# Rotary exchange by four ScalarE block copies in place of a TensorE permutation, with another opening order and another place for some scalings

### Which function is being tuned?

```python
def apply_rope(x, cos, sin):
    x1, x2, x3, x4 = jnp.split(x, 4, axis=-1)          # four blocks of 32 of the 128 head dimensions
    rot = jnp.concatenate([-x2, x1, -x4, x3], axis=-1)
    return (x * cos + rot * sin).astype(x.dtype)
...
mod = (jax.nn.silu(c) @ w_ada[l] + b_ada[l])
shift1, scale1, gate1, shift2, scale2, gate2 = jnp.split(mod, 6, axis=-1)
h = rms_norm(x, g_attn) * (1 + scale1) + shift1
proj = h @ w_in                                        # convolution 1024, then q, k, v of both attentions
a, gt = jnp.split(u_conv, 2, axis=-1)
y_conv = silu(layer_norm(depthwise_conv(a * sigmoid(gt)) + b))
x = x + gate1 * (concat([y_conv, y_g, y_w]) @ w_out)
h2 = rms_norm(x, g_mlp) * (1 + scale2) + shift2
x = x + gate2 * (square(relu(h2 @ w_mlp1)) @ w_mlp2)
```

### What was edited?

The product with `perm` is replaced by four ScalarE copies of 32 partitions each, from `zq` into `rot` in SBUF; VectorE's multiply by the sines then works in place on `rot`. The 21 small loads of vectors and sinks move from the SyncE queue to the GpSimd queue. The opening's convolution slices are loaded as one transfer of 512 contiguous columns each instead of two of 256, so that the first two banks hold the values and the last two the gates; ScalarE copies the values out of their banks and both gates are applied behind them. TensorE multiplies four units of the first quarter before it turns the small vectors. At a norm 12 tiles instead of 14 are scaled before the statistics, and the last four are scaled between the normalised tiles.

```diff
@@ SyncE and GpSimd
-            sp.dma_start(sinks[:, :, :].rearrange("p l h -> p (l h)"),
-                         t["sink"].rearrange("l h -> (l h)").partition_broadcast(P)).then_inc(sinks_in, 16)
...
-                    sp.dma_start(vrows[r:r + src.shape[0], l, b, :], src).then_inc(vecs_in, 16)
-            w_conv = t["w_in"][0][:, 0:2 * CONV].rearrange("(q k p) (g c n) -> p q g k c n", q=QUARTERS, k=4, g=2, c=2)
+            w_conv = t["w_in"][0][:, 0:2 * CONV].rearrange("(q k p) (c n) -> p q k c n", q=QUARTERS, k=4, c=2)
...
-                    for g in range(2):
-                        sp.dma_start(raw[:, j % 4, 4 * g:4 * g + 4, :], w_conv[:, j // 2, g, :, j % 2, :])\
-                          .then_inc(raw_landed[j % 4], 16)
+                    sp.dma_start(raw[:, j % 4, :, :].rearrange("p (k g) n -> p k (g n)", g=2), w_conv[:, j // 2, :, j % 2, :])\
+                      .then_inc(raw_landed[j % 4], 16)
...
+                    pool.dma_start(vrows[r:r + rows_of.shape[0], l, b, :], rows_of).then_inc(vecs_in, 16)
+            pool.dma_start(sinks[:, :, :].rearrange("p l h -> p (l h)"),
+                         t["sink"].rearrange("l h -> (l h)").partition_broadcast(P)).then_inc(sinks_in, 16)
@@ where both splits read a slice
+    def raw_chunk(n, o, slot, sub):
+        if isinstance(n, int) and 8 * n + o < OPEN_STEPS:
+            return raw[:, slot, :, :].rearrange("p (k g) n -> p k g n", g=2)[:, :, sub, :]
+        return raw[:, slot, 4 * sub:4 * sub + 4, :]
@@ TensorE
+            for u in range(4):
+                quarter_unit(u)
             pe.wait_ge(vecs_in, 16 * 10 * DEPTH)
...
-            for u in range(8):
+            for u in range(4, 8):
...
-                        if l == 0 and step in (16, 20):
-                            pe.wait_ge(conv_gated, g + 1)
+                        if l == 0 and step == 16:
+                            pe.wait_ge(conv_copied, 2)
+                        elif l == 0 and step == 20:
+                            pe.wait_ge(gate_sig, 2)
...
-                def exchange(l, r, z):
-
-                    after(pe, rope_done, 8 * l + r)
-                    if r in (4, 5):
-                        pe.wait_ge(act2_ready, l * ACT2_LAYER + 2 * r - 7)
-                    pe.matmul(pb[5][:, 0:TOK], perm, zq[:, z:z + 2, P:TOK], start=True, stop=True)\
-                      .then_inc(swap_ready, 1)
@@ ScalarE, opening
+            def open_values(g):
+
+                act.wait_ge(half_used, 13 + g)
+                act.activation(zc[:, 2 * g:2 * g + 2, :], pb[g][:, :].rearrange("p (c q) -> p c q", c=2),
+                               ACT.Copy).then_inc(conv_copied, 1)
...
-                    if o == 16:
-                        open_sigmoid(0)
+                    if o >= 16:
+                        open_values(o - 16)
             split_hi(0, 18)
-            open_sigmoid(2)
+            open_sigmoid(0)
+            open_sigmoid(1)
@@ ScalarE, mixer
+                    if step == 25:
+                        act.wait_ge(k_normed, l + 1)
+                        exchange(0, KG)
+                    if step in (27, 29):
+                        act.wait_ge(q_scaled, 3 * l + (step - 25) // 2)
+                        exchange((step - 25) // 2, QG + step - 27)
+                    if step == 33:
+                        act.wait_ge(q_scaled, 3 * l + 3)
+                        exchange(3, QG + 4)
+                    if step in (41, 45, 48, 52):
+                        r = {41: 4, 45: 5, 48: 6, 52: 7}[step]
+                        act.wait_ge(bank_freed, n4 + 20 + 2 * (r - 4))
+                        exchange(r, KW if r == 4 else WIN_Q[2 * (r - 5)])
...
+                def exchange(r, z, l=l):
+
+
+                    after(act, rope_done, 8 * l + r - 1)
+                    for to in range(0, P, 32):
+                        of = to ^ 32
+                        ins = act.activation(rot[to:to + 32, r % 2, :].rearrange("p (h q) -> p h q", h=2),
+                                             zq[of:of + 32, z:z + 2, P:TOK], ACT.Copy)
+                    ins.then_inc(swap_ready, 1)
@@ ScalarE, norms
-                                for k in {3: (0, 1), 4: (2, 3), 5: (4, 5), 6: (6, 7), 7: (8, 9), 8: (10, 11), 9: (12,), 10: (13,)}[o]:
+                                for k in range(2 * (o - 3), min(2 * (o - 2), 12)):
                                     scaled(kind, l, c, k)
...
-                    for k in (14, 15):
-                        scaled(*(("out", l, -1) if shift == SHIFT2 else ("down", l - 1, CHUNKS - 1)), k)
                     act.wait_ge(mods_done, vectors_done(l, shift))
-                    norm_tiles(q, shift, l, range(KT))
+                    for k in range(0, KT, 2):
+                        norm_tiles(q, shift, l, (k, k + 1))
+                        if k < 8:
+                            scaled(*(("out", l, -1) if shift == SHIFT2 else ("down", l - 1, CHUNKS - 1)), 12 + k // 2)
@@ VectorE
-            split_lo(0, 18)
-            open_gate(2)
+            split_lo(0, 18)
+            for first in (0, 2):
+                gate(0, first, gate_values(first))
...
-                    own.done(dve.tensor_tensor(rt, pb[5][:, 0:TOK].rearrange("p (h q) -> p h q", h=2),
-                                               rows2(sinT), ALU.mult))
+                    own.done(dve.tensor_tensor(rt, rt, rows2(sinT), ALU.mult))
```

More of the change, by code:

```diff
@@ L235, in build @@
     vecs_turned, vecs_ready = sem("vecs_turned"), sem("vecs_ready")
-    x_turned, x_ready, x_summed, conv_gated = sem("x_turned"), sem("x_ready"), sem("x_summed"), sem("conv_gated")
+    x_turned, x_ready, x_summed, conv_gated, conv_copied = sem("x_turned"), sem("x_ready"), sem("x_summed"), sem("conv_gated"), sem("conv_copied")
     cache_landed = [sem("cached_keys_landed"), sem("cached_values_landed")]
@@ L456, in vector @@
                     pool.dma_start(ada[:, k % 2, :], src[:, k, bass.ds(m_src * D, D)]).then_inc(ada_landed[k % 2], 16)
+            for l in range(DEPTH):
+                for b, r, rows_of in (
+                    (0, V_BADA, t["b_ada"][l].rearrange("(r p) -> r p", p=P)),
+                    (0, V_GATTN, t["g_attn"][l].rearrange("(r p) -> r p", p=P)),
+                    (0, V_GMLP, t["g_mlp"][l].rearrange("(r p) -> r p", p=P)),
+                    (1, V_TAP, t["conv_w"][l].rearrange("k (r p) -> (k r) p", p=P)),
+                    (1, V_CONVB, t["conv_b"][l].rearrange("(r p) -> r p", p=P)),
+                    (2, V_LNG, t["conv_ln_g"][l].rearrange("(r p) -> r p", p=P)),
+                    (2, V_LNB, t["conv_ln_b"][l].rearrange("(r p) -> r p", p=P)),
+                    (2, V_QN, t["q_norm_g"][l:l + 1]),
+                    (2, V_KN, t["k_norm_g"][l:l + 1]),
+                    (2, V_GF, t["g_final"].rearrange("(r p) -> r p", p=P)),
+                ):
+                    pool.dma_start(vrows[r:r + rows_of.shape[0], l, b, :], rows_of).then_inc(vecs_in, 16)
+            pool.dma_start(sinks[:, :, :].rearrange("p l h -> p (l h)"),
+                         t["sink"].rearrange("l h -> (l h)").partition_broadcast(P)).then_inc(sinks_in, 16)
             for m in range(PRE_JOBS // 4, VECTORS):
@@ L732, in mix_ops @@
                         sums(2 * KV, [qsq[:, 2, :], qsq[:, 3, :]])
[L733 to L737, removed]
                     if step == VECTOR_STEP[l] + 1:
@@ L743, in mix_ops @@
                         sums(2 * KV + 4, [qsq[:, c, :] for c in range(4)])
-                        pe.wait_ge(q_scaled, 3 * l + 3)
-                        exchange(l, 3, QG + 4)
                     if step == 36:
@@ L748, in mix_ops @@
                         turn4([zq[:, VG + v, s * P:(s + 1) * P] for s in range(S) for v in range(KV)])
-                    if step == 41:
-                        pe.wait_ge(bank_freed, n4 + 20)
-                        exchange(l, 4, KW)
                     if step == 43:
@@ L754, in mix_ops @@
                         turn4([zq[:, z, 0:P] for z in (KG, KG + 1, KW, KW + 1)])
[L755 to L760, removed]
                     if step == 47:
@@ L862, in _, with split_hi @@
         def _(act):
-            def split_hi(n, o, opening=False):
+            def split_hi(n, o):
                 s, sub = chunk_place(n, o)
-                act.wait_ge(raw_landed[s], 32 * (o // 8 + 1) if opening else 16 * (n + o // 8 + 1 + OPEN_PAIRS))
+                act.wait_ge(raw_landed[s], 16 * (n + o // 8 + 1))
                 after(act, half_used, 8 * n + o - 3)
-                act.activation(hi[:, o % 4, :, :], raw[:, s, 4 * sub:4 * sub + 4, :], ACT.Copy).then_inc(hi_ready, 1)
+                act.activation(hi[:, o % 4, :, :], raw_chunk(n, o, s, sub), ACT.Copy).then_inc(hi_ready, 1)
             def ada_rows(v):
@@ L894, in norm_tiles, with open_sigmoid @@
                                        bias=mods[:, l, shift + k, s:s + 1]).then_inc(norm_hi, 1)
-            def open_sigmoid(first):
-                act.wait_ge(half_used, 14 + first)
```

(29 more changed lines are left out.)

### What does the profiler show before the change?

The page is one execution under the profiler, slowest core; times in us unless marked ns, Lnnn a source line. Parts: engine busy times, 40 slices in busy tenths (PEclk is TensorE's granted clock), DMA queues, the critical chain, the costliest instruction groups (busy, mean ns, idle before and its releaser), DMA issues.

```text
span 2296.1 us, 36571 instructions
## 1 busy us (share of the span) xinstructions
PE 2240.2 (98%) x13582; PEld 1840.9 (80%) x13582; DVE 1447.7 (63%) x2477; ACT 1116.0 (49%) x1824; POOL 85.2 (4%) x164
## 2 busy tenths in 40 slices
PE   6899999999999999999999999999999999999998
PEld 3677777778877887887887777887788888888887
DVE  2378756756655665665567875666566666666665
ACT  2244564744444444444456445665454445544444
POOL 0000000000000000000000000000000000000000
PEclk7899999999999999999999999999999999999999
DMA  9998779797689579669856887567856656556653
GB/s 358 401 358 314 280 263 318 273 323 253 192 305 312 185 246 321 230 191 324 283 196 232 306 294 270 185 188 267 280 182 196 192 186 194 184 183 191 194 186 108
DMA packets 402936, 570.70 MB, mean 249 GB/s; under 512 B 10180, under 2 KB 365048, under 8 KB 382072
## 3 DMA queue, kind: packets, MB, share of 16 engines
q1 hardware_dynamic: 377464, 399.07, 53.4%
q0 software_dynamic: 23040, 167.78, 18.9%
q10 hardware_dynamic: 2304, 2.10, 0.3%
HBM read 565.76 MB, written 3.15 MB: 248 GB/s over the span
## 4 chain that ended last, share of the span: by engine, by line
PE 88%; DMA 3%; ACT 3%; DVE 2%; SPq 2%; issue 1%; ACTq 0%; DVEq 0%; POOLq 0%
PE bank L608 44%; PE bank L611 22%; PE bank L702 7%; PE bank L499 6%; PE bank L705 4%; DMA ada<-in_w_ada 3%; SPq L402 1%; ACT hi L868 1%; PE bank L535 1%; ACT xg L947 1%; DMA raw<-in_w_in 1%; PE bank L644 1%; DVE lo L1167 0%; PE bank L538 0%; PE bank L825 0%
## 5 line engine op out<-in xcount | busy, mean ns | idle before, releaser
L1167 DVE TENSOR_TENSOR lo<-raw,hi 128x1024 fp32r<-128x1024 f32 x688 | 825.2, 1223 | 454.1 <-ACT hi L868 452.8
L868 ACT ACTIVATE hi<-raw 128x1024 fp32r<-128x1024 f32 x688 | 709.9, 1054 | 483.2 <-PE bank L611 310.5
L608 PE MATMUL bank<-act,hi 128*128 128x512 f32 x2304 | 724.8, 396 | 1.2 <-DVE tsum L1372 1.2
L608 PE MATMUL bank<-hs,hi 128*128 128x512 f32 x2048 | 651.0, 399 | 3.9 <-DVE hs L1228 3.9
L611 PEld LDWEIGHTS bank<-act,lo 128*128 128x128 f32 x2304 | 432.8, 188 | 102.4
L611 PEld LDWEIGHTS bank<-hs,lo 128*128 128x128 f32 x2048 | 386.4, 189 | 92.1
L611 PE MATMUL bank<-act,lo 128*128 128x256 f32 x2304 | 452.7, 278 | 0.0
L611 PE MATMUL bank<-hs,lo 128*128 128x256 f32 x2048 | 403.9, 279 | 0.0
L608 PEld LDWEIGHTS bank<-act,hi 128*128 128x128 f32 x2304 | 350.7, 189 | 5.6 <-issue 3.4
L608 PEld LDWEIGHTS bank<-hs,hi 128*128 128x128 f32 x2048 | 313.0, 189 | 38.0 <-issue 37.8
L953 ACT ACTIVATE tmp<-bank 128x256 f32<-128x256 f32 x328 | 108.2, 381 | 378.2 <-PE bank L611 312.6
(11 more groups left out here) (166 smaller groups left out, 1283.9 us busy)
## 6 DMA issues: line engine op xcount, KB each, us to landing
raw<-in_w_mlp SPq DMA_DIRECT2D x256, 1024.0 KB, 5.8
ada<-in_w_ada POOLq DMA_DIRECT2D x160, 1024.0 KB, 7.5
raw<-in_w_in SPq DMA_DIRECT2D x48, 1024.0 KB, 5.0
raw<-in_w_out SPq DMA_DIRECT2D x32, 1024.0 KB, 5.4
pre_a<-in_w_ada SPq DMA_DIRECT2D x32, 512.0 KB, 8.6
pre_q<-in_w_ada SPq DMA_DIRECT2D x16, 512.0 KB, 10.7
ada<-in_w_ada SPq DMA_DIRECT2D x16, 512.0 KB, 10.7
raw<-in_w_in SPq DMA_DIRECT2D x16, 512.0 KB, 10.0
```

What stands on the lines that cost most here:

```text
L608: pe.matmul(pb[2 * g + j][:, :], hi[:, h, k, j * P:(j + 1) * P], acts[:, k_, :], start=(k_ == 0), stop=False)
L868: act.activation(hi[:, o % 4, :, :], raw[:, s, 4 * sub:4 * sub + 4, :], ACT.Copy).then_inc(hi_ready, 1)
L1167: dve.tensor_tensor(lo[:, o % 4, :, :], raw[:, s, 4 * sub:4 * sub + 4, :], hi[:, o % 4, :, :].bitcast(f32), ALU.subtract).then_inc(lo_read ...
```

### How long did it take before?

| | kernel before |
|---|---|
| median time | 2301.3 us |
| the profiled execution's own time | 2297.81 us |
| its span in the profile | 2296.1 us |
| TensorE matmul busy | 2240.2 us (98%) |
| VectorE busy | 1447.7 us (63%) |
| ScalarE busy | 1116.0 us (49%) |
| GpSimd busy | 85.2 us (4%) |
| mean granted clock of TensorE | 0.986 |
| DMA | 570.70 MB, mean 249 GB/s |

### What was expected?

TensorE was taken to set the pace outside the opening, and transfers to set the opening. Sum: 2301.3 - 9.5 (exchange) - 3.5 (opening) - 1.5 (norms) + 1 (waits) = 2287.8 us; predicted 2288 us, range 2280 to 2297.

### Did it help?

New time over old: 0.9976, so close to no change.

The changed kernel takes 2296.12 us (median of 20, 2291.9 to 2299.87) against 2301.56 us before (median of 20); the ratio is 0.9976, 95% interval 0.997 to 0.9982. That is 5.4 us, where 13.3 us were forecast.

What follows compares the result with a forecast made beforehand.

Steps and rivals of the forecast that it cites:

- the exchange: Mixers of both layers: taking 16 products off TensorE gives about 9.5 us, against 1 us charged for waits on ScalarE's copies.
- the opening: Kernel start, set by transfers: the first modulation load is issued some 8 us earlier, which saves 3.5 us.
- the scalings: Norms: two fewer scalings ahead of the statistics save about 0.5 us at each of three norms, 1.5 us in all.
- I charge 1 us for waits: Mixer: ScalarE's 24 us of copies hide behind splits made three steps ahead, except perhaps late; 1 us added.
- The products: Mixers: 16 exchange products, eight a layer, leave TensorE for about 9.5 us, nearly all of it on the path.
- The rival forecast: ScalarE's order: copies delay splits and softmax, 24 us reach TensorE against 14.5 saved, about 2311 us; slower by over 0.2%: 0.06.

### Why was the prediction wrong, and where it was right?

The direction was right and the size was not: 2288 us were forecast, in a range of 2280 to 2297, and the kernel took 2296.12 us. The time lies in the range, but the gain is 5.4 us where 13.3 us were forecast. Judged by the kernel with all 16 exchanges back on TensorE (2297.55 us), the exchange gave 1.4 us of the 8.5 forecast, and the opening and the scalings together gave 4.0 us of 5.0.

**The main cause: the last of the eight rotary exchanges of each layer, four ScalarE copies, costs about 2.7 us a layer.** With that exchange alone put back on TensorE and the other seven left on ScalarE the kernel took 2290.77 us, 5.35 us less than the changed kernel. In the changed kernel these copies stand in the mixer's step 52 (a step is the product of one weight slice), ahead of a table load, the square root of the convolution's layer norm, another table load and the exponentials of a head. TensorE's next scores need the bank that these exponentials read. It was idle for 1.71 us, as long as the four copies take (1.69 us), and its granted clock then was 0.50 for 3.4 us, which at half the rate is some 1.7 us more. Less the product saved, that makes the 3.0 us that the trace shows there in each layer, of which 0.24 us come back by step 57. In the trace of the kernel with the scalings alone put back, whose mixer is the same, TensorE waited the same 1.71 us in both layers and the clock stayed at 1.00; there the loss was 1.71 us a layer. So the wait is the sure part, and the low stretch comes in some executions and not in others; how often is not known. With four further copies put ahead of it the wait grew to 3.4 us and the kernel to 2300.35 us.

Of the cost of a low stretch the Trainium skill ("TensorE: Matmul & The Clock Gate", section "HAM oscillation — how this bites in real kernels") says that it is the throttled time times one minus the ratio of the two clocks; this trace agrees, with 3.4 us at half giving 1.7 us of the 3.4 us lost before the product is taken off, and the two traces with and without the low stretch part by 1.5 to 1.6 us over these two steps.

**The failed step: "I charge 1 us for waits", since ScalarE splits each weight slice three steps ahead.** The split does run ahead, and seven exchanges of eight brought no added wait for ScalarE: no product of TensorE waited for the high or low part of a slice in the mixer. But the softmax doesn't run ahead. Its scores, maxima, exponentials and transposes pass between three engines within a step or two through one bank of scores, and the copies were put into ScalarE's order ahead of them. The term was sized by ScalarE's busy share (21.14 of 26 us) instead of by the next thing that TensorE wants from ScalarE in that step. It was put at 1 us and measured 5.6 us (2.8 us in each of two layers) in the trace of the changed kernel, or 3.4 us where the clock did not fall; the 5.35 us between the medians lie near the upper figure. The two products saved there, about 0.45 us each, are already set off in these figures; the forecast sum counts them apart, and in its terms the 5.6 us are about 6.5 us.

The 1.28 us of each table load stood in the trace before. The Trainium skill ("ScalarE: Activation LUTs", section "What ACT_TABLE_LOAD costs") states about 1283 ns for the load, which the rows here show as 1.28 us, and about 1380 ns of drain beside it. Here the copies end at 291.03 us, the load runs from 291.06 to 292.34 us and the square root starts at 292.35 us; no drain of that size stands on either side, and the measurement decides.

**The place within the step is not what matters, as far as was shown.** With the four copies put behind the exponentials the kernel took 2295.98 us. The wait of step 52 went, and one of 1.22 us came at step 54: the copies then delayed the next slice's high part, VectorE's low part, and behind it the maxima of the next head. In that trace the layer loses 1.84 us there instead of 2.8 (or 1.71, where the clock did not fall); the medians don't tell the two kernels apart.

**The products were worth less than counted.** 9.5 us were forecast for 16, from 0.66 us of busy time each and what was read as 0.54 to 0.63 us in the chain of waits (its rows reach 0.67). In 11 of the 14 steps where the changed kernel hid an exchange the traces part by 0.43 to 0.48 us; in the other three they part by 0.61 to 1.05 us. The kernel with 14 exchanges on ScalarE is 6.8 us faster than the one with none (2290.77 against 2297.55 us), 0.48 us each, so 16 would be worth 7 to 8 us. The two records of a product overlap what stands beside them, as TensorE's rows before show (start, length): the next product begins 0.25 us into the 0.60 us of the pair.

```profile
191.85 0.60 PE L802 MATMUL bank<-zq,cst 128*128 128x256 f32 x2
192.10 0.81 PE L702 MATMUL bank<-hs,hi 128*128 128x512 f32 x2
```

The busy time of such a pair is no measure of what its removal gives. With all 16 back on TensorE the kernel took 2297.55 us: the exchange as changed is worth 1.4 us, not 8.5, and that is within the noise.

Part of the gain also went to a wait of another kind. In step 31 of layer 0 all five traces with exchanges on ScalarE lose 1.2 to 1.5 us against before, and TensorE waits for a load of modulation weights; the kernel before and the one with all products back on TensorE lose nothing there. The changed kernel's row:

```profile
191.64 1.06 PE L505 MATMUL bank<-ada,cT 128*32 128x512 f32 x8 [1.05 <-DMA ada<-in_w_ada]
```

No run tested whether TensorE merely arrives too early there or the load itself comes later.

**The opening came near its forecast.** 3.5 us were forecast. In the profiled executions of the changed kernel and the five variants, whose opening is the same, it ended 1.2 to 4.1 us sooner than in the one trace of before, 3.0 us in the mean of six. The spread goes with the opening's last low clock stretch, near 120 us: two traces without one ended 3.9 and 4.1 us sooner, three with 3.4 us of it 3.0 to 3.1 us, and one with 6.8 us of it 1.2 us (the trace of before has 3.4 us of it). The 0.75 MB more of the first 30 us are 1.8 us at 407 GB/s. From 60 to 90 us the rate went from 398 to 407 GB/s, which may come of the longer runs of the weights; no run took them alone. Opening and scalings together gave 4.0 us.

**The scalings gave nothing that can be measured.** 1.5 us were forecast from TensorE's 8.04 us of work in 10 us at the norm. With the old order of the scalings the kernel took 2296.54 us, 0.4 us from the changed one, though the spread of the times alone would still admit 1.5 us. TensorE waits 2.0 us for the first normalised tile in both. The chain there runs from the last residual through square, statistics, square root, reciprocal and spread, and the two scalings that were moved stand beside it. An idle TensorE and a busy ScalarE in one stretch don't say that the one waits for the other's last work.

The rival forecast, that the 24 us of copies come through to TensorE and the kernel takes about 2311 us, did not come true: ScalarE did 26.9 us more, and in its trace about 5.6 us came through to TensorE, at one place in each layer.

### What carries over to other kernels?

Before work goes to an engine with time to spare, list for each place what the bottleneck engine wants from it next and how soon, and put a price on each place by itself. A share of busy time over 26 us hid a chain of two table loads and three exponentials with no slack in it. Moving everything but the tight one can be worth more than moving all: with 14 of 16 exchanges moved the whole change gained 10.8 us (2290.77 against 2301.56 us), with all 16 it gained 5.4 us.

### What did the runs show of the hardware?

- A ScalarE copy of 32 partitions by 256 columns took 415 ns, against 381 ns for one of 128x256 from PSUM: with a quarter of the partitions, and from SBUF, it was no cheaper, and four such copies took 1.69 us.
- The same idle time of TensorE, 1.71 us, was followed in the changed kernel's trace by 3.4 us at half clock in both layers, 0.7 us after it ended, and in the trace with the scalings put back by none in either layer. With four more copies ahead of those four the idle time was 3.4 us, and 3.4 us at half clock followed in one layer and 6.8 us in the other. In the variant with the copies behind the exponentials the wait was 1.22 us, and its clock record has no low stretch in either mixer.
- 21 small loads cost GpSimd about 0.5 us each to issue, from 1.41 to 12.04 us, and the SyncE queue's first large load was issued at 3.21 instead of 11.52 us.
